# Up-projection pairs as seven block products, with the four weight sums of a pair on GpSimd

## The chip, the cores and the metric

One core of one Trainium2 chip runs the whole program. The metric is the time of one execution on the device, in microseconds (us). Times of parts come from one profiled execution.

## What is computed

The reference is two layers of a decoder trunk over 1024 tokens and 16 learned ones, T = 1040. The part that the change touches is the gated MLP with a causal convolution, `_conv_ffn`:

```python
u = x @ w_up
u = sum(conv_w[CONV_WIDTH - 1 - j] * _shift(u, j) for j in range(CONV_WIDTH)) + conv_b
gate, val = jnp.split(u, 2, axis=-1)
return (jax.nn.silu(gate) * val) @ w_down
```

Here x has 1024 features, w_up is 1024 x 5632 (2816 gate and 2816 value columns), and w_down is 2816 x 1024. The result is added to alpha times the residual and normalised.

## The kernel before, in words

Activations lie transposed: 128 features on the partitions, tokens along the free axis, padded to TP = 1044 = 3 x 348. Every float32 operand of a matrix product is split in two parts, a rounded high part and the rest as a low part, and a product is three passes: high x high, high x low, low x high (`product`, L198 to L210). Each layer is a row of phases, each with its own semaphores: input projections, the latent attention (L877), the recurrent branch, and one long phase (L2294) that holds the merging of the branches, the output projection, the first normalisation, the up-projection, the down-projection and the second normalisation.

**Up-projection.** The 5632 columns are 22 pairs p, each of 128 gate columns ("g") and 128 value columns ("v"). A half is one `product` over eight k tiles, three passes and three column blocks: 72 multiplications of 128x128 by 348 columns, 144 a pair, into banks 0 to 2 (g) or 3 to 5 (v) of PSUM. Pair 0 is made by `two_products` (L212), k tile by k tile, as the normalisation hands over h_hi (ScalarE) and h_lo (VectorE). The weights of a half (1024 x 128, 512 KB) come by one DMA of SyncE (SP) into w_raw[u % 2]; GpSimd (POOL) makes the high part and the low part (`split_unit`, L248 to L256). The second half's weights of pair 1, "early", are split long before.

After a half, ScalarE copies it from PSUM to up (L2773) and makes the convolution's first tap with its bias in cv (L2777); VectorE adds the other two taps with two scalar_tensor_tensor operations (L2932 and L2934, named t1 and t0); ScalarE applies SiLU to the gate (L2782); VectorE multiplies gate and value (L2940, "f"), and SP stores f in DRAM (L2433). In pair 0 ScalarE also scales the eight rows of acc, the residual (L2763).

**Down-projection.** It already uses seven block products in the place of eight (Winograd's form of Strassen's scheme): w_down and f are cut into 2 x 2 blocks, the products 1, 5, 6, 7, 3, 4, 2 (`ORDER`) run one after the other, each for four blocks of 128 outputs, as 28 units of 66 multiplications of 260 columns (L2603). The sums of w_down's blocks are made by GpSimd during the first pairs of the up-projection (`weight_sums`, L2514 to L2526: four operations of 128x512 for each of eleven k), and stored in DRAM. The unit's weights come into one of three slots; ScalarE makes the high part (L2787), GpSimd the low part (L2553). The pieces of f come into a ring; ScalarE and VectorE split them (L2805, L2946). VectorE adds each unit's result to acc (L2969).

**What sets the order.** Each engine runs its own list of instructions in the order in which the code issues them, and waits for semaphores on the way. A `Steps` object gives every step a name and a count; `wait_ge(x.sem, x.of(0, "name"))` waits for that step. So an instruction that waits holds up everything behind it on its engine. SP's DMAs are such a list too.

```python
with pool.Fori(0, KD - 1) as i:
    for s in range(2):
        split_unit(pool, i * 2 + (2 + s), s, i + 2, m_loaded, m_hi_done, m_split, (m_used.sem, m_used.of(i * 2 + (1 + s))), RT * P)
```

GpSimd's list in the merging stage, above, shows splits of 128x512, the size of the new weight pieces.

## Time and profile before

| what | value |
|---|---|
| runs | 3903.97, 3908.56, 3909.49 us; median 3908.56 |
| profiled execution, its own time | 3908.2 us |
| its span | 3906.4 us, mean granted clock of TensorE 0.989 |
| busy share of the span | PE 96%, weight loads 87%, VectorE (DVE) 55%, ScalarE (ACT) 31%, GpSimd (POOL) 29% |
| chain that ended last, largest lines | L207 (all `product` calls) 16%, L2603 5%, the rest under 1% each |

How to read it: the busy shares are means over stages of different kinds. The chain is followed back from the last instruction, and covers the last quarter of the span, which is most of the second layer's last phase. A group's mean mixes calls made alone and beside other engines. A line of a timeline gives start, duration, engine, line, operation, output and inputs; an engine's idle time before it and who ended it stand in brackets.

### The profile page before, as it was taken

The numbers are of one execution on the slowest core, as the hardware profiler recorded it, in microseconds if no ns is written. First come the engines' busy times: TensorE is split into PE (matmuls) and PEld (weight loads), VectorE is DVE, ScalarE is ACT, GpSimd is POOL, SyncE is SP. The second block draws the span as 40 slices with busy tenths as digits, with TensorE's granted clock in tenths as the row PEclk, the third lists the DMA queues.
The fourth block names the chain that finished last, engine by engine and source line by source line (L and its number), as shares of the span: only waits on it lengthen the run. The fifth ranks groups of instructions, "written<-read, shape, count | busy, mean of one in ns | idle before, by whom it ended". The sixth has DMA issues, their size and how long they took to land. (4 is left out here: it accounts for less than half of the span.)

```text
span 3906.4 us, 67634 instructions
## 1 busy us (share of the span) xinstructions
PE 3739.1 (96%) x28923; PEld 3399.9 (87%) x28923; DVE 2147.9 (55%) x2581; ACT 1194.4 (31%) x1681; POOL 1139.4 (29%) x520
## 2 busy tenths in 40 slices
PE   6998999999999999999999999999999999999998
PEld 6566989987998999999985679888879899999997
DVE  2254447565577554466533544585655765544675
ACT  4254124223114222233333530441231232222334
POOL 4000420000354773334400014000014367633341
PEclk9999999999999999999999999999999999999999
DMA  5420245422423442253324213463324135422532
GB/s 113 125 70 26 76 148 182 132 77 83 126 60 108 157 149 79 66 202 120 87 66 110 56 36 105 146 197 95 80 93 127 60 119 161 132 66 88 189 124 73
DMA packets 468185, 420.76 MB, mean 108 GB/s; under 512 B 104443, under 2 KB 396503, under 8 KB 467911
## 3 DMA queue, kind: packets, MB, share of 16 engines
q1 hardware_dynamic: 447656, 364.99, 31.4%
q10 hardware_dynamic: 20255, 51.78, 3.6%
q8 instruction: 213, 3.49, 0.4%
q14 instruction: 61, 0.50, 0.0%
HBM read 288.21 MB, written 128.50 MB: 107 GB/s over the span
## 5 line engine op out<-in xcount | busy, mean ns | idle before, releaser
L253 POOL TENSOR_TENSOR w_hi<-w_raw,consts 128x1024 fp32r<-128x1024 f32 (+1 forms) x158 | 275.8, 1745 | 2039.2 <-PE psum L207 1050.3
L207 PE MATMUL psum<-h_hi,w_hi 128*128 128x348 f32 x3552 | 764.1, 324 | 6.5 <-SPq L1144 4.4
L207 PE MATMUL psum<-h_lo,w_hi 128*128 128x348 f32 x3552 | 758.6, 322 | 0.0
L207 PE MATMUL psum<-h_hi,w_lo 128*128 128x348 f32 x3552 | 757.2, 322 | 0.0
L207 PEld LDWEIGHTS psum<-h_hi,w_hi 128*128 128x128 f32 x3552 | 600.1, 189 | 12.7 <-ACT lat_sq L746 4.9
L207 PEld LDWEIGHTS psum<-h_lo,w_hi 128*128 128x128 f32 x3552 | 602.4, 188 | 0.0
L207 PEld LDWEIGHTS psum<-h_hi,w_lo 128*128 128x128 f32 x3552 | 598.6, 188 | 0.0
L255 POOL TENSOR_TENSOR w_lo<-w_raw,w_hi 128x1024 fp32r<-128x1024 f32 (+1 forms) x158 | 402.9, 2550 | 12.4
L2932 DVE SCALAR_TENSOR_TENSOR cv_g<-up_g,vecs,cv_g 128x1044 f32<-128x1044 f32 x44 | 111.4, 2531 | 190.4 <-ACT cv_g L2777 190.4
L946 PE MATMUL psum<-kh,qh 96*116 96x512 f32 (+6 forms) x480 | 167.5, 463 | 4.5 <-SPq L903 4.5
L2773 ACT ACTIVATE up_v<-psum 128x1044 f32<-128x1044 f32 x44 | 46.0, 1046 | 372.5 <-PE psum L207 372.5
L1223 DVE TENSOR_TENSOR diff<-raw_p 128x1044 f32<-128x1044 f32 x28 | 51.4, 1836 | 186.4 <-ACT raw_p L1211 145.9
L2773 ACT ACTIVATE up_g<-psum 128x1044 f32<-128x1044 f32 x44 | 46.0, 1046 | 343.5 <-PE psum L207 333.3
L2969 DVE TENSOR_TENSOR acc<-acc,psum 128x520 f32<-128x520 f32 x112 | 72.5, 689 | 139.6 <-PE psum L2603 139.4
L1869 DVE TENSOR_TENSOR am<-psum,pair_mask 104x416 f32<-104x416 f32 x160 | 87.1, 586 | 104.1 <-PE psum L1715 104.0
L2932 DVE SCALAR_TENSOR_TENSOR cv_v<-up_v,vecs,cv_v 128x1044 f32<-128x1044 f32 x22 | 72.8, 3310 | 128.7 <-ACT cv_v L2777 128.7
L2932 DVE SCALAR_TENSOR_TENSOR cv_last<-up_v,vecs,cv_last 128x1044 f32<-128x1044 f32 x22 | 70.7, 3211 | 127.5 <-ACT cv_last L2777 127.5
L960 PE MATMUL psum<-ident,pr 116*116 116x116 f32 (+1 forms) x720 | 102.9, 270 | 31.3 <-ACT prt L1032 19.5
L960 PEld LDWEIGHTS psum<-ident,pr 116*116 116x116 f32 (+1 forms) x720 | 74.3, 137 | 65.3 <-ACT prt L1032 35.6
L946 PEld LDWEIGHTS psum<-kh,qh 96*116 96x116 f32 (+1 forms) x480 | 77.1, 184 | 57.9 <-issue 52.1
L1019 ACT ACTIVATE pr<-psum,nmax 116x116 f32<-116x116 f32 (+5 forms) x144 | 107.1, 745 | 63.2 <-DVE nmax L1063 61.9
L1032 ACT ACTIVATE prt<-psum 116x464 f32<-116x464 f32 (+5 forms) x200 | 87.9, 461 | 101.2 <-PE psum L960 100.6
(468 smaller groups left out, 7337.3 us busy)
## 6 DMA issues: line engine op xcount, KB each, us to landing
w_raw<-in_w_up SPq DMA_DIRECT2D x86, 512.0 KB
w_raw<-in_w_in SPq DMA_DIRECT2D x68, 512.0 KB
wsum<-in_w_down SPq DMA_DIRECT2D x88, 256.0 KB, 3.7
wsum_scratch<-wsum SPq DMA_DIRECT2D x22, 1024.0 KB, 5.1
gate_scratch<-gst ACTq DMA_DIRECT2D x32, 522.0 KB, 2.8
gbuf<-gate_scratch SPq DMA_DIRECT2D x32, 522.0 KB, 3.5
prep_scratch<-prep ACTq DMA_DIRECT2D x8, 2080.0 KB
pc<-prep_scratch SPq DMA_DIRECT2D x20, 832.0 KB, 4.5
```

The source lines that it names most:

```text
L207: last = nc.tensor.matmul(bank[:, n, :], w(k), x(k)[:, nrange(n)], start=(k == 0 and q == 0), stop=(k == kt - 1 and q == 2))
L253: nc.gpsimd.tensor_tensor(w_hi[s][:, 0:width], w_raw[s][:, 0:width], consts[:, 4:5].broadcast_to([P, width]), ALU.mult).then_inc(hi_done.s ...
L255: nc.gpsimd.tensor_tensor(w_lo[s][:, 0:width], w_raw[s][:, 0:width], w_hi[s][:, 0:width], ALU.subtract).then_inc(split.sem, 1)
L946: last = nc.tensor.matmul(score_view(e, c, min(c + 512, n), width(i)), qh[g % 2][e][:, i * QB:end_of(i)], kh[g % 2][e][:, c:min(c + 512, n ...
L960: last = nc.tensor.transpose(psum[0:width(c), 6 + n % 2, (c % 4) * QB:(c % 4) * QB + width(i)], pr[e][0:width(i), c * QB:end_of(c)], ident ...
L1019: acts.did(nc.scalar.activation(pr[e][0:rows, 0:n], score_view(e, 0, n, rows), ACT.Exp, bias=nmax[e][0:rows, :], accum_out=rsum[t % 2][0:r ...
L1032: flip_copy(act, lambda o, x: nc.scalar.activation(o, x, ACT.Copy), acts, t, e, q, blocks)
L1223: me.did(nc.vector.tensor_tensor(d[rows, :], raw[rows, 0:TP], raw[rows, 1:TP + 1], ALU.subtract), names[0])
L1869: dves.did(tt(am[c % 3][:, h, :], psum[0:CH, B_AT + h % 2, 0:4 * CH], pair_mask[:, :], ALU.mult), f"am{c}_{h}")
L2773: acts.did(nc.scalar.activation(up[x_, tile][:, 2:TP + 2].rearrange("p (b n) -> p b n", b=NB), pset[col], ACT.Copy), f"r{x_}{p}")
L2932: dves.did(stt(c[:, :], t[:, 1:TP + 1], vecs[:, at + 2 * FT:at + 2 * FT + 1], c[:, :], ALU.mult, ALU.add), f"t1{x_}{p}")
L2969: ddn.did(nc.vector.tensor_tensor(t, t, psum[:, b:b + 2, 0:TQ], ALU.add), f"d{i}_{j}_{q}")
```

## The change

Pairs 0 and 1 stay as they were. Pairs 2 to 21 are made by seven block products. The matrix of a pair's weights is cut into 2 x 2 blocks: gate or value columns by the lower or upper 512 features; the activations into 2 x 2: features by first or second 520 tokens. Each product is 128 columns by 512 features by 520 tokens: 4 k tiles, three passes, two banks of 260 columns (`block_product`). For a pair:

- SP loads the gate columns into raw_g and the value columns into raw_v, one buffer of each. raw_g of pair p + 1 waits for the low half of A12 of pair p, raw_v for the low half of A22.
- GpSimd makes the sums S1 to S4 (128x512 each), then the seven low halves in the order A11, S2, A12, S1, S3, S4, A22. ScalarE makes the seven high halves; each waits for the product of the pair before that uses the same buffer. In the kernel before GpSimd made two high and two low halves of 128x1024 a pair.
- TensorE runs P1, P6, P2, P5, P7, P3, P4; P2, P3 and P4 add to what P1, P5 and P7 left in PSUM after these were copied or summed out.
- ScalarE copies out R1 (after P1) and C11 (after P2), VectorE makes U2, R5, C22, C12 and C21 (one operand in PSUM, 128x520). Then the taps, now with all three from SBUF, SiLU and the product, 1040 columns wide.

The sums of the activations' blocks (four tensors t1 to t4, 16 operations of 128x520, then high and low halves) are made once a layer, during pairs 0 and 1, from the normalised rows in acc. Their space and that of the weight pieces comes from buffers that were free or from acc itself, which is stored in DRAM as its rows are done and read back during the last pair and after it (acc_back); the eight scalings of acc move behind that. The sums of w_down move to the attention's phase, still on GpSimd, with their loads and stores on SP there. At the start of the down-projection the banks and the order of the loads change: the first pieces of f are loaded after P5 of the last pair, slot b after f of the last pair, xq and yq one unit later.

```diff
+                def wsum_store(k):
+                    sp.wait_ge(sums.sem, sums.of(0, f"s4_{k}"))
+                    sp.dma_start(wsum_d[:, :, :, k, :].rearrange("q j p n -> p (q j) n"),
...
+                wsum_load(0)
+                wsum_load(1)
                 for g in range(RT):
+                    for k in (range(0, 3), range(3, 7), range(7, KF), range(0))[g]:
+                        wsum_store(k)
+                        if k + 2 < KF:
+                            wsum_load(k + 2)
                     if g + 2 < RT:
                         load_heads(g + 2)
                     store_pair(g)
...
                 pool.wait_ge(next_in, 32)
                 for u in range(2):
                     split_next(pool, u, next_hi, next_lo)
+                sums.give(pool)
+                for k in range(KF):
+                    weight_sums(k)
...
+        NCONV = 2
+        BACK_FIRST, BACK_LAST = (0, 4, 7, 1, 5), (2, 3, 6)
+        WP = MF * P
+        A11, S2, A12, S1, S3, S4, A22 = range(7)
+        PRODUCTS = ("P1", "P6", "P2", "P5", "P7", "P3", "P4")
+        piece_hi_w = place("piece_hi_w", [P, 7, WP], F32R, mid_at)
+        piece_lo_w = place("piece_lo_w", [P, 7, WP], F32R, mid_at + 7 * 4 * WP)
...
+        raw_g = place("raw_g", [P, 2, WP], F32, w_at)
+        raw_v = place("raw_v", [P, 2, WP], F32, w_at + 4096)
+        sum1, sum2, sum4 = (place(f"sum{n}", [P, WP], F32, w_at + 8192 + 2048 * i) for i, n in enumerate((1, 2, 4)))
...
+        weight_piece = {A11: raw_g[:, 0, :], A12: raw_g[:, 1, :], S3: raw_v[:, 0, :], A22: raw_v[:, 1, :],
+                        S1: sum1[:, :], S2: sum2[:, :], S4: sum4[:, :]}
...
+                def raw_gate(p):
+                    if p == NCONV:
+                        sp.wait_ge(split.sem, split.of(3))
...
+                        sp.wait_ge(w_los.sem, w_los.of(0, f"{A12}_{p - 1}"))
+                        sp.wait_ge(ssum.sem, ssum.of(0, f"S4_{p - 1}"))
+                    sp.dma_start(raw_g[:, :, :].rearrange("p a (k n) -> p (a k) n", n=P), up_source(2 * p)).then_inc(raw_g_in, 16)
+
+                def raw_value(p):
+                    if p > NCONV:
+                        sp.wait_ge(w_los.sem, w_los.of(0, f"{A22}_{p - 1}"))
+                    sp.dma_start(raw_v[:, :, :].rearrange("p a (k n) -> p (a k) n", n=P), up_source(2 * p + 1)).then_inc(raw_v_in, 16)
 
...
+                for k in range(KD):
+                    sp.wait_ge(n1.dve.sem, n1.dve.of(0, f"n{k}"))
+                    sp.dma_start(acc_d[k], acc[:, k, :]).then_inc(acc_out, 16)
+                raw_gate(NCONV)
+                raw_value(NCONV)
+                f_store(0)
+                for p in FAST:
+                    if p < LAST:
+                        raw_gate(p + 1)
+                        raw_value(p + 1)
+                    else:
+                        down_unit(1)
+                        down_unit(0)
+                    f_store(p - 1)
+                def acc_back(k):
+                    sp.dma_start(acc[:, k, :], acc_d[k]).then_inc(acc_in[0 if k in BACK_FIRST else 1], 16)
+                sp.wait_ge(pes.sem, pes.of(0, f"P2_{LAST}"))
+                acc_back(0)
...
+                sp.dma_start(raws_b[:, :, :], quarter(5, 6, 0, 0)).then_inc(ring_in[0], 16)
+                acc_back(4)
+                sp.wait_ge(f_out[0], 16 * (FT // 2))
+                acc_back(7)
+                sp.wait_ge(pes.sem, pes.of(0, f"P7_{LAST}"))
+                acc_back(1)
+                sp.wait_ge(pes.sem, pes.of(0, f"P3_{LAST}"))
+                sp.dma_start(raws_c[:, :, :], quarter(6, KF, 0, 0)).then_inc(ring_in[1], 16)
+                acc_back(5)
+                sp.wait_ge(pes.sem, pes.of(0, f"P4_{LAST}"))
+                for k in BACK_LAST:
+                    acc_back(k)
                 down_unit(2)
...
+                def weight_sum(p, n):
+                    tt = nc.gpsimd.tensor_tensor
+                    if n == 1:
+                        if p == NCONV:
+                            pool.wait_ge(pes.sem, pes.of(0, "g0"))
+                        pool.wait_ge(raw_v_in, 16 * (p - NCONV + 1))
+                        if p > NCONV:
+                            pool.wait_ge(w_los.sem, w_los.of(0, f"{S1}_{p - 1}"))
+                        ins = tt(sum1[:, :], raw_v[:, 0, :], raw_v[:, 1, :], ALU.add)
...
+                    ssum.did(ins, f"S{n}_{p}")
+
...
+                w_los.give(pool)
+                ssum.give(pool)
+                split_unit(pool, 0, 0, 1, loaded, hi_done, split, (m_used.sem, m_used.of(3 * KD - 1)))
+                pool.wait_ge(n1.dve.sem, n1.dve.of(0, f"d{KD - 1}"))
+                split_unit(pool, 1, 1, 1, loaded, hi_done, split, (m_used.sem, m_used.of(3 * KD)))
+                split_unit(pool, 2, 1, 2, loaded, hi_done, split, (pes.sem, pes.of(0, "v0")))
+                for p in FAST:
+                    for n in range(1, 5):
+                        weight_sum(p, n)
+                    for q in range(7):
+                        pool.wait_ge(w_his.sem, w_his.of(0, f"{q}_{p}"))
+                        w_los.did(nc.gpsimd.tensor_tensor(piece_lo_w[:, q, :], weight_piece[q], piece_hi_w[:, q, :], ALU.subtract), f"{q}_{p}")
...
+                def block_product(p, q, bank, hi, lo, more, free, ready=None):
+
+                    pe.wait_ge(w_los.sem, w_los.of(0, f"{q}_{p}"))
+                    pe.wait_ge(*free)
+                    for k in range(MF):
...
+                        w_h, w_l_ = (t[:, q, k * P:(k + 1) * P] for t in (piece_hi_w, piece_lo_w))
+                        for n, (w, x_) in enumerate(((w_h, hi), (w_h, lo), (w_l_, hi))):
+                            for c in range(2):
+                                last = nc.tensor.matmul(psum[:, bank + c, 0:TQ], w, x_(k)[:, c * TQ:(c + 1) * TQ], start=(not more and k == 0 and n == 0),
+                                                        stop=(k == MF - 1 and n == 2), skip_group_check=True)
+                    pes.did(last, f"{PRODUCTS[q]}_{p}")
...
+                def fast_products(p):
+
+                    first = p == NCONV
+                    block_product(p, A11, 0, *h_block(0, 0), False, (acts.sem, acts.of(0, "cg1")) if first else (eva.sem, eva.of(0, f"C11_{p - 1}")))
+                    block_product(p, S2, 2, *t_block(2), False, (acts.sem, acts.of(0, "cv1")) if first else (evd.sem, evd.of(0, f"U2_{p - 1}")), 2)
+                    block_product(p, A12, 0, *h_block(1, 0), True, (eva.sem, eva.of(0, f"R1_{p}")))
+                    block_product(p, S1, 4, *t_block(1), False, (acts.sem, acts.of(0, "cv1")) if first else (evd.sem, evd.of(0, f"C12_{p - 1}")), 1)
+                    block_product(p, S3, 6, *t_block(3), False, (acts.sem, acts.of(0, "cv1")) if first else (evd.sem, evd.of(0, f"C21_{p - 1}")), 3)
+                    block_product(p, S4, 4, *h_block(1, 1), True, (evd.sem, evd.of(0, f"R5_{p}")))
+                    block_product(p, A22, 6, *t_block(4), True, (evd.sem, evd.of(0, f"C22_{p}")), 4)
...
+                def region_free(act):
+
+                    act.wait_ge(tsum.sem, tsum.of(0, f"4_{MF - 1}"))
+                    act.wait_ge(acc_out, 16 * KD)
+                    act.wait_ge(n1.dve.sem, n1.dve.of(0, f"lo{KD - 1}"))
...
+                taken(0, "g")
+                taken(0, "v")
+                gated(0)
+                t_high(3)
+                t_high(2)
+                taken(1, "g")
+                weight_high(NCONV, A11)
+                weight_high(NCONV, S2)
+                t_high(1)
+                weight_high(NCONV, A12)
+                weight_high(NCONV, S1)
+                gated(1)
+                weight_high(NCONV, S3)
+                weight_high(NCONV, S4)
+                t_high(4)
+                weight_high(NCONV, A22)
+                taken(1, "v")
+                for p in FAST:
+                    first_out(p)
+                    gate_out_(p)
+                    if p < LAST:
+                        for q in (A11, S2, A12, S1, S3):
+                            weight_high(p + 1, q)
+                        fast_tap(p, "g")
+                        weight_high(p + 1, S4)
+                        fast_tap(p, "v")
+                        weight_high(p + 1, A22)
                         gated(p)
...
+                slot_high(0)
+                for k in range(6):
+                    piece_high(0, k)
+                fast_tap(LAST, "g")
+                slot_high(1)
+                fast_tap(LAST, "v")
...
+                def block_sum(p, name):
+
+                    uv0, uv1, ug1 = (two(row(p, x_)[:, 2 + c * TD:2 + (c + 1) * TD]) for x_, c in (("uv", 0), ("uv", 1), ("ug", 1)))
+                    bank, other, out, after_ = {"U2": (2, uv0, uv0, "P6"), "R5": (4, uv0, uv1, "P5"), "C22": (6, uv1, uv1, "P7"),
+                                                "C12": (4, uv0, ug1, "P3"), "C21": (6, uv0, uv0, "P4")}[name]
+                    dve.wait_ge(pes.sem, pes.of(0, f"{after_}_{p}"))
...
+                    evd.did(nc.vector.tensor_tensor(out, psum[:, bank:bank + 2, 0:TQ], other, ALU.add), f"{name}_{p}")
...
+                for n in (1, 3):
+                    for k in range(MF):
+                        token_sum(n, k)
+                conv(0, "g")
+                for n in (2, 4):
+                    for k in range(MF):
+                        token_sum(n, k)
+                conv(0, "v")
+                product_of(0)
+                dve.wait_ge(pes.sem, pes.of(0, "g0"))
+                nc.vector.memset(row(NCONV, "ug")[:, 0:2], 0.0).then_inc(pads, 1)
+                token_low(2)
+                token_low(1)
+                conv(1, "g")
+                token_low(3)
+                token_low(4)
+                conv(1, "v")
+                product_of(1)
+                for p in FAST:
+                    block_sum(p, "U2")
+                    block_sum(p, "R5")
+                    block_sum(p, "C22")
```

## Rows read from the trace of the kernel before

**Rows 1.** Windows, layer 2: up-projection, down-projection's start; PE, PEld, DVE, ACT, POOL, clock, DMA, GB/s
```profile
3145.10:3626.20 481.10, 481.10 (x3026) 481.10 (x3026) 256.58 (x113) 126.86 (x124) 275.73 (x127) 1.00 0.37 117
3626.20:3666.50 40.30, 31.59 (x265) 31.39 (x263) 25.09 (x25) 14.17 (x20) 12.16 (x4) 0.95 0.87 301
```
**Rows 2.** Chain that ended last, layer 2: start us, us, what
```profile
2995.12 4.76 DMA w_raw<-in_w_out
...
3145.10 481.06 PE psum L207 x3024
...
3647.44 14.35 DMA slot_a_raw<-wsum_scratch
```
**Rows 3.** Windows, as in rows 1: up-projection, down-projection, after its stop
```profile
3200.00:3300.00 100.00, 100.00 (x630) 100.00 (x630) 56.87 (x23) 23.27 (x22) 77.47 (x36) 1.00 0.51 164
3700.00:3720.00 20.00, 20.00 (x169) 20.00 (x169) 9.06 (x16) 5.22 (x6) 9.69 (x3) 1.00 0.31 105
3666.50:3673.20 6.70, 6.70 (x33) 6.70 (x34) 6.70 (x12) 2.27 (x3) 0.77 (x1) 0.55 0.83 324
```
**Rows 4.** Timeline of GpSimd in one pair: start us, us, instruction
```profile
3238.86 2.41 POOL L255 TENSOR_TENSOR w_lo<-w_raw,w_hi 128x1024 fp32r<-128x1024 f32 x1
3241.23 2.29 POOL L2520 TENSOR_TENSOR wsum<-wsum 128x512 f32<-128x512 f32 x1
3243.60 2.18 POOL L2522 TENSOR_TENSOR wsum<-wsum 128x512 f32<-128x512 f32 x1
...
3248.11 1.29 POOL L2526 TENSOR_TENSOR wsum<-wsum 128x512 f32<-128x512 f32 x1
3249.36 1.90 POOL L253 TENSOR_TENSOR w_hi<-w_raw,consts 128x1024 fp32r<-128x1024 f32 x1
```
**Rows 5.** Timeline of VectorE in the same pair, and a later tap alone
```profile
3238.96 3.41 DVE L2932 SCALAR_TENSOR_TENSOR cv_v<-up_v,vecs,cv_v 128x1044 f32<-128x1044 f32 x1 [6.17 <-ACT cv_v L2777]
3242.41 2.22 DVE L2934 SCALAR_TENSOR_TENSOR cv_v<-up_v,vecs,cv_v 128x1044 f32<-128x1044 f32 x1
...
3471.47 1.31 DVE L2934 SCALAR_TENSOR_TENSOR cv_v<-up_v,vecs,cv_v 128x1044 f32<-128x1044 f32 x1
```
**Rows 6.** Timeline of both engines in the merging stage
```profile
2919.86 1.04 POOL L253 TENSOR_TENSOR w_hi<-w_raw,consts 128x512 fp32r<-128x512 f32 x1 [2.78 <-PE psum L207]
...
2919.94 1.25 DVE L2885 TENSOR_TENSOR z<-psum,gbuf 128x1044 f32 x1 [3.98 <-PE psum L207]
...
2920.98 1.30 POOL L255 TENSOR_TENSOR w_lo<-w_raw,w_hi 128x512 fp32r<-128x512 f32 x1
...
2921.11 2.27 DVE L2881 TENSOR_TENSOR x_lo<-mt,x_hi 128x1044 f32 x1
```
**Rows 7.** Groups of instructions: busy us, mean ns, idle before
```profile
L2969 DVE TENSOR_TENSOR acc<-acc,psum 128x520 f32<-128x520 f32 x112 | 72.5, 689 | 139.6 <-PE psum L2603 139.4
...
L2763 ACT ACTIVATE acc<-acc,ab 128x1044 f32<-128x1044 f32 x16 | 17.1, 1172 | 0.0
```
**Rows 8.** Timeline of SyncE, issue of a lone weight load
```profile
3470.36 0.37 SPq L246 DMA_DIRECT2D w_raw<-in_w_up  x1
```
**Rows 9.** Windows, as in rows 1, of the stretch in which that load moves
```profile
3470.90:3473.30 2.40, 2.40 (x18) 2.40 (x17) 2.26 (x3) 0.00 (x0) 0.00 (x0) 1.00 0.70 207
```
**Rows 10.** Timeline of ScalarE, end of the up-projection
```profile
3618.05 2.75 ACT L2805 ACTIVATE ring_a_hi<-ring_a_raw 128x520 fp32r<-128x520 f32 x5
```
**Rows 11.** Timeline of VectorE, product of pair 0
```profile
3157.63 1.88 DVE L2940 TENSOR_TENSOR cv_v<-cv_v,cv_g 128x1044 f32<-128x1044 f32 x1 [3.60 <-ACT cv_g L2782]
```
**Rows 12.** Waits of TensorE, layer 2: us in total, times, longest
```profile
PE psum L2603 <- POOL slot_a_lo L2553: 8.7, 1, 8.7
```
**Rows 13.** Windows, as in rows 1, of the attention, layer 1
```profile
181.50:378.00 196.50, 174.92 (x1487) 116.90 (x1488) 105.41 (x276) 107.67 (x280) 8.49 (x4) 1.00 0.20 52
...
207.60:216.40 8.80, 8.19 (x64) 5.05 (x60) 5.80 (x12) 5.00 (x13) 8.49 (x4) 1.00 0.01 2
```
**Rows 14.** Timeline of VectorE in the attention
```profile
214.89 1.57 DVE L1083 COPY rb<-rinv 116x128 f32<-116x128 f32 x1
```

More of the change, by code:

```diff
@@ L154, in build @@
     w_raw = [after(f"w_raw{i}", [P, 1024]) for i in range(2)]
-    w_hi = [after(f"w_hi{i}", [P, 1024], F32R) for i in range(2)]
-    w_lo = [after(f"w_lo{i}", [P, 1024], F32R) for i in range(2)]
+    w_hi, w_lo = [], []
+    for i in range(2):
+        w_hi.append(after(f"w_hi{i}", [P, 1024], F32R))
+        w_lo.append(after(f"w_lo{i}", [P, 1024], F32R))
     w_end = cursor[0]
@@ L829, in layer @@
         spread = [after(f"spread{p}", [P, QB]) for p in range(2)]
+        wsum = [after(f"wsum{i}", [P, 4, MF * P]) for i in range(2)]
         assert cursor[0] <= pair_at
@@ L881, in layer @@
             next_in, next_hi, next_lo = sm[13:16]
+            wsum_in, wsum_out = sm[16:18], sm[18:20]
+            sums = Steps(sm[20], [f"{n}{k}" for k in range(KF) for n in ("s1_", "s3_", "s2_", "s4_")])
+            w_dn = a["w_down"][l]
             def score_view(e, lo, hi, rows):
@@ L1992, in layer @@
-        up = {(x_, i): after(f"up_{x_}{i}", [P, TP + 2]) for i in range(2) for x_ in "gv"}
-        cv = {(x_, i): cv_last if (x_, i) == ("v", 1) else after(f"cv_{x_}{i}", [P, TP]) for i in range(2) for x_ in "gv"}
-        lsq_end = cursor[0]
+        db = after("db", [P, MF])
+        assert cursor[0] <= TOP, (cursor[0], TOP)
+        NCONV = 2
[3 more added lines that the diff above has]
+        PRODUCTS = ("P1", "P6", "P2", "P5", "P7", "P3", "P4")
@@ new lines, in layer, with row @@
+        row_first = rows("first", t_at[1][0], t_at[1][0] + ROW, t_at[4][0], t_at[4][0] + ROW)
+        row_second = rows("second", low_row[0], acc_row, low_row[2], low_row[1])
+        row_even = {"ug": place("ug_row", [P, TP + 2], F32, w_row[0]), "cg": place("cg_row", [P, TP], F32, w_row[1]),
+                    "uv": row_second["ug"], "cv": row_second["cg"]}
+        row_odd = {"ug": row_even["ug"], "cg": row_even["cg"], "uv": row_second["uv"], "cv": row_second["cv"]}
+        def row(p, x_):
+            return (row_first if p == 0 else row_second if p == 1 else (row_even, row_odd)[p % 2])[x_]
@@ L1996, in layer @@
+        lsq = [place(f"lsq{i}", [P, TP], F32, TOP + ROW * i) for i in range(2)]
+        lsq_end = TOP + 2 * ROW
         PAIR = 4 * TD
@@ L2422, in wsum_store @@
[L2422 to L2429 removed]
+                    load_unit(sp, n, u % 2, loaded, split, [(kview(KD), up_source(u))])
@@ L2766, in _, with tap @@
                 slot_hi.give(act)
+                eva.give(act)
+                w_his.give(act)
+                this.give(act)
+                def tap(p, x_, src, view):
+                    at = V_CW + "gv".index(x_) * FT + p
+                    acts.did(nc.scalar.activation(view(row(p, "c" + x_)), src, ACT.Identity,
+                                                  scale=vecs[:, at + 4 * FT:at + 4 * FT + 1], bias=vecs[:, at + 6 * FT:at + 6 * FT + 1]), f"c{x_}{p}")
                 def taken(p, x_):
-                    col, tile = "gv".index(x_), p % 2
+                    bank = pset["gv".index(x_)]
@@ new lines, in first_out, with gate_out_ @@
+                def first_out(p):
+                    act.wait_ge(pes.sem, pes.of(0, f"P1_{p}"))
+                    act.wait_ge(dves.sem, dves.of(0, f"t0v{p - 2}" if p > NCONV else "t0g1"))
+                    eva.did(nc.scalar.activation(two(row(p, "uv")[:, 2:2 + TD]), psum[:, 0:2, 0:TQ], ACT.Copy), f"R1_{p}")
+                def gate_out_(p):
+                    act.wait_ge(pes.sem, pes.of(0, f"P2_{p}"))
+                    if p > NCONV:
+                        act.wait_ge(dves.sem, dves.of(0, f"t0g{p - 1}"))
+                    eva.did(nc.scalar.activation(two(row(p, "ug")[:, 2:2 + TD]), psum[:, 0:2, 0:TQ], ACT.Copy), f"C11_{p}")
@@ new lines, in _, with tap @@
+                tlos.give(dve)
+                evd.give(dve)
+                for p, x_ in ((0, "ug"), (0, "uv"), (1, "ug"), (1, "uv")):
+                    nc.vector.memset(row(p, x_)[:, 0:2], 0.0).then_inc(pads, 1)
+                nc.vector.tensor_tensor(db[:, :], vecs[:, V_L1B + MF:V_L1B + KD], vecs[:, V_L1B:V_L1B + MF], ALU.subtract).then_inc(pads, 1)
+                dve.wait_ge(pads, 5)
+                def tap(p, x_, n):
+                    c, t, at = row(p, "c" + x_)[:, 0:T], row(p, "u" + x_), V_CW + "gv".index(x_) * FT + p
+                    if n:
+                        dve.wait_ge(acts.sem, acts.of(0, f"c{x_}{p}"))
+                    else:
+                        dve.wait_ge(dves.sem, dves.of(0, f"t1{x_}{p}"))
+                    dves.did(stt(c, t[:, n:T + n], vecs[:, at + 2 * n * FT:at + 2 * n * FT + 1], c, ALU.mult, ALU.add), f"t{n}{x_}{p}")
```

387 lines of the change are left out of this document (217 added, 170 removed).

## The prediction

> **What bounds the kernel now.** I read the page's share of busy time first (TensorE 96%, the others 29 to 55%), then one table by stage for the second layer, then the chain that ended last, then single engines in one pair. In the up-projection TensorE is busy for all of its 481.1 us at clock 1.00, GpSimd for 276 and VectorE for 257 [rows 1]. The chain runs through that stage on TensorE alone, as 3024 multiplications in 481.06 us [rows 2]; these are the last 21 of 22 pairs, so a pair takes 22.91 us. The first layer shows the same stage. Nothing but fewer TensorE cycles can shorten it, as long as the other engines keep up with a shorter pair. That condition is the question here.
>
> **TensorE's part.** At full clock 100 us hold 630 multiplications of 348 columns, 158.7 ns each, and 20 us hold 169 of the 260-column ones of the down-projection, 118.3 ns each [rows 3]. A pair was 144 of the first; pairs 2 to 21 become 7 products of 4 x 3 x 2 = 24 of the second, 168 x 118.3 = 19.88 us, one product 2.84. The gain is 22.91 - 19.88 = 3.03 us a pair, 20 pairs, two layers: 121 us, if TensorE never waits.
>
> **GpSimd's part.** A fast pair puts 11 operations of 128x512 on GpSimd: four sums (S1 to S4) and seven low halves. Alone, such an operation takes 1.29 us, and the next starts 1.25 us after its start (3248.11 to 3249.36) [rows 4]. Beside VectorE it takes 2.2 to 2.3. In rows 4 and 5 the two engines alternate: the low half ends at 3241.27, the tap that had begun at 3238.96 ends at 3242.37, 1.10 later; the sum that had begun at 3241.23 ends at 3243.52, 1.15 later; the next tap at 3244.63, 1.11 later [rows 4, 5]. So a tap or a gate product (two operands in SBUF) does not run beside a GpSimd operation, it stands in line, and costs GpSimd's run 1.1 us. With one operand in PSUM it does not: z took 1.25 us beside a GpSimd operation that took its usual 1.04, and 112 sums from PSUM took 0.69 on the mean, though low halves run in that stage too [rows 6, 7]. The low half right after z, 128x512, took 1.30 while VectorE's x_lo waited for it and took 2.27 [rows 6]. The new block sums (U2, R5, C22, C12, C21) are of this kind and cost GpSimd nothing.
>
> The Trainium skill, "SBUF — State Buffer", section "Who interferes with whom", has a rule for this: a VectorE instruction with two SBUF inputs and a GpSimd instruction that reads SBUF exclude one another on a shared port, and the first one holds it for its whole instruction. By that a tap would cost the line its full 1.31 us, and the sum below would be some 23 us larger (13 pairs x 2 layers x 4.5 x 0.2). The rows agree that one waits, but show 1.10 to 1.11; the sum goes by the rows.
>
> Now the order. raw_value(p+1) waits for the low half of A22 of pair p, GpSimd's last operation of that pair, and S1 of pair p+1, GpSimd's first, waits for that load. So GpSimd stands still for one load in every pair. A lone 512 KB load of w_up, issued at 3470.36, has moved its bytes (207 GB/s x 2.4 us) by 3473.3: 2.9 us [rows 8, 9]; the one in the chain, beside other transfers, took 4.76 [rows 2]. Those are the ends; I take 2.9, since only one other load and one 520 KB store share the pair; 0.1 for the semaphores. The loop is 11 x 1.25 + 0.3 (three sums that wait for the one before: 0.08 each [rows 4]) + 3.0 = 17.05 us, plus 1.1 for each of the five VectorE operations (four taps, one product) that falls in the run and not in the load: 20.35 with three, 21.45 with four, 22.55 with five. TensorE needs 19.88. **So GpSimd's loop, not TensorE, sets the pair**, unless at most two collide.
>
> It does not bind at once. A11 of the next pair is ready about 3.0 + 5 x 1.25 + 0.3 + 2 x 1.1 = 11.8 us after raw_value is issued, and may be ready 19.88 us into the pair, so raw_value may be issued up to 8 us into it. It starts at about 2 to 3 (A22's high half follows C21 and the v tap, 0.7 + 1.2 + 0.6 us [rows 7, 10]), and slips by what the loop with three or four is over 19.88, 0.5 to 1.6 us, say 0.8, a pair. I take seven pairs at 19.88 and thirteen at 22.0, midway between four and five: 425.2 us for twenty pairs, against 458.2. Gain 33.0 a layer, **66 in all**.
>
> **VectorE and ScalarE.** VectorE in a pair: five block sums of 0.69, four taps of 1.3 when alone [rows 5], a product of 1.25 (as z), 9.9 us; with every one of the five standing in line (2.3) 15. Its longest chain, P3's end to the next P3 (C12, ScalarE tap, t1g, C21, t0g, t1v, t0v, f, U2, R5), is 4 x 0.69 + 1.2 + 5 x 1.3 to 2.3 + P3's 2.84 = 13.3 to 18.3 us, under 19.88. ScalarE: seven high halves of 0.55 (five pieces of 520 took 2.75 [rows 10]), two taps, SiLU and two evacuations, 8.5 us. Neither binds.
>
> **The start of the fast pairs.** P6 of pair 2 uses bank 3 and waits for v1's tap on ScalarE, which stands behind everything else of that queue. After f0 (now done at 3159.5 [rows 11]; the new sums on VectorE delay it by about 4.8 us, eight of 0.6, less the 3.6 for which it waited, as ScalarE had eight acc rows ahead of its SiLU) come rg1, cg1, A11, S2 and four pieces of t1 (5.6 us); low t1 and two taps on VectorE (3.3 to 5.3); SiLU, S3, S4, four pieces of t4, A22 and the two of v1 (7.3). That is 3177 to 3179; P1 ends at 3145.1 + 22.91 + 2.84 = 3170.9. TensorE waits 6 to 8 us; I take 8. After the stop at the start of the down-projection 6.7 us went at a granted clock of 0.55, 33 multiplications where 57 fit: 2.8 us [rows 3]. So 11 us a layer; bounds 0 (another order of arrivals) and 15.
>
> **The start of the down-projection.** Before, TensorE stopped there for 8.7 us for one weight [rows 12], whose load took 14.35 us [rows 2] among others (301 GB/s [rows 1]). Now acc (4.3 MB) comes back through the same stretch, the first pieces are loaded only after P5 of the last pair, and slot b waits for f of the last pair; in exchange xq and yq come one unit later. I cost about 1.5 us for the first pieces, 4.4 for the second unit (slot_high(1) stands behind a tap) and 3.9 for the third: 9.8 against 8.7, +1 a layer; bounds -9 and +15.
>
> **The attention.** The 44 sums of w_down move there: 55 us of GpSimd in a 196.5 us stage in which it works 8.5 us, with 22 MB more to move where 52 GB/s move now [rows 13]. SP issues wsum_store ahead of load_heads, for heads two groups later. One VectorE operation there is hit: the copy rb of 116x128 took 1.57 beside GpSimd [rows 14]; about 10 of 36 would be, at most 1.3 each: 0 to 13 us. In the 8.8 us that GpSimd worked TensorE stayed 93% busy, against 89% in the whole stage [rows 13]. I take 2. What leaves the up stage with these sums is no TensorE time. The stores of acc (4.3 MB) lie beside pairs 0 and 1; the memset and the sum for db are under 0.1 us.
>
> **Sum.** The profiled execution took 3908.2 us (span 3906.4), 0.4 under the median 3908.56. 3908.2 - 66 + 2 x (11 + 1 + 2) = **3870 us**.
>
> **Rivals.**
> A second way is *TensorE-bound throughout*: only two VectorE operations collide, as f and t0v fall in the load. For it: 17.05 + 2.2 = 19.25 < 19.88, and VectorE's chain follows P3 and P4 while the load follows shortly after. Against it: t1g, C21 and t0g come when the last low halves are due, and hold them up. 3908.2 - 121 + 28 = 3815.
>
> *The loop eats more than the gain* (slower): five collisions from the first fast pair, and a load slowed by raw_gate and the f store. 22.55 with 2.9 us, 23.5 with 3.9. 20 x 2 x (22.55 - 22.91) + 28 = +14, 3922; with 23.5, 3960. It decides from a mean loop of 22.2 us, where 40 x 0.7 equals the 28 of the edges. For it: slip goes one way, and a late GpSimd meets all five.
>
> *Nothing to see*: a mean pair near 22.2, or edges at their upper bounds with the forecast's loop; 3900 to 3916.
>
> The Trainium skill, "GPSIMD Engine Reference", section "4.1 Engine selection", sends elementwise sums to VectorE and calls GpSimd about twice as slow with two inputs. The rows agree (1.29 us for 512 against 0.69 for 520 columns [rows 7]); by the rule the four sums on VectorE would shorten a loop of 22.0 by some 2.4 us to below TensorE's 19.88, and give the second way's time. This change has them on the dearer engine, so the forecast does not move.
>
> **Numbers.** Forecast 0.45, TensorE-bound 0.22, slower 0.23, nothing 0.10. About 0.2%, 8 us, is what a measurement of this kernel tells from no change. The forecast's own tail over 3900 is small: faster 0.66, same 0.10, slower 0.24. The range takes the TensorE-bound case with its edges a little better, and the slower case up to the middle: 3810 to 3942. The likeliest case alone is 3845 to 3895.
>
> **What would show it.** A pair on TensorE at 19.9 us first and about 22 later; TensorE idle ahead of P1 or P6 with a GpSimd low half as releaser; GpSimd waiting for raw_value about 3 us in each pair; 128x512 operations of 1.3 and 2.3 us; a stop of about 8 us ahead of the first P6, released by ScalarE. Wrong, if all twenty pairs take 19.9, if pairs exceed 22.9, if block sums stretch beside GpSimd, or if the attention grows by over 5 us.

## The result, and the profile after

The changed kernel takes 3942.7 us (median; 3939.2 to 3945.0), the kernel before 3909.0 on the same chip: ratio 1.0086, 95% interval 1.0068 to 1.0103. It is slower by 34 us, where 39 us less was forecast; the range ended at 3942. The profiled execution took 3945.0 us, its span is 3943.2. One execution of the kernel with the sums on VectorE, below, ran at a granted clock of 0.843 and took 4073.7 us; it is left out of that kernel's time.

First the page of the changed kernel: busy shares, the shares of the chain that ended last by engine, and the two loads of a pair with their median time to landing.

```profile
PE 3676.7 (93%) x29883; PEld 3328.8 (84%) x29883; DVE 2252.7 (57%) x2849; ACT 1334.0 (34%) x1993; POOL 1453.5 (37%) x800
...
PE 12%; POOL 8%; DMA 3%; DVE 2%; issue 1%; ACT 1%; POOLq 0%; SPq 0%; DVEq 0%; ACTq 0%
...
raw_g<-in_w_up SPq DMA_DIRECT2D x40, 512.0 KB, 3.9
raw_v<-in_w_up SPq DMA_DIRECT2D x40, 512.0 KB, 4.4
```

GpSimd works 37% of the span, and yet it and a DMA have 11% of the span in the chain that ended last; before, the chain ran through this stage on TensorE alone [rows 2]. A low share of the whole says nothing of a stage. So the stages, as windows (columns as in rows 1): for each layer the first fast pair, the next ones, the remaining ones, TensorE's stop behind them; last the attention.

```profile
1244.10:1279.20 35.10, 23.13 (x168) 22.96 (x169) 24.24 (x22) 14.77 (x24) 21.86 (x17) 0.81 0.19 60
1279.20:1359.70 80.50, 80.50 (x674) 80.50 (x674) 49.55 (x41) 33.38 (x48) 62.20 (x41) 1.00 0.23 73
1359.70:1712.90 353.20, 318.73 (x2523) 315.56 (x2521) 195.87 (x150) 121.09 (x174) 278.13 (x161) 0.96 0.23 73
1712.90:1717.60 4.70, 0.00 (x0) 0.02 (x1) 0.83 (x2) 1.50 (x3) 1.14 (x1) 0.82 1.04 401
3187.30:3219.80 32.50, 21.62 (x170) 21.43 (x169) 23.10 (x22) 12.47 (x19) 19.53 (x15) 0.84 0.21 66
3219.80:3280.40 60.60, 60.60 (x506) 60.49 (x506) 35.89 (x31) 25.19 (x36) 44.41 (x31) 1.00 0.22 71
3280.40:3654.70 374.30, 338.72 (x2690) 335.34 (x2688) 208.99 (x160) 128.72 (x186) 293.74 (x170) 0.96 0.23 70
3654.70:3663.00 8.30, 0.00 (x0) 0.01 (x1) 0.82 (x2) 1.95 (x4) 3.15 (x1) 0.70 1.04 402
178.60:375.10 196.50, 176.37 (x1486) 117.36 (x1486) 111.70 (x274) 108.45 (x280) 64.23 (x48) 0.99 0.57 168
```

A pair is 168 multiplications. In the second window four pairs take 80.5 us, 20.13 each, and TensorE is busy throughout. Then the pair lengthens: fifteen pairs in 353.2 us (layer 1), sixteen in 374.3 (layer 2), some 23.5 each, with TensorE idle for a tenth of the time. Before, a pair took 22.91. With pair 1, which is made as before, the 21 pairs of a layer take 492.6 and 490.4 us, against 481.1 [rows 1]. In the attention GpSimd now works 64 us of the 196.5 and DMA moves 168 GB/s instead of 52 [rows 13]; from its first product to its last it takes 195.0 us in layer 1, before 193.4.

What follows calls GpSimd's work from one load of raw_v to the next its loop. Why 23.5: the chain of waits in layer 2 (start us, us, what), one pair of it.

```profile
3409.74 4.26 DMA raw_v<-in_w_up
3414.01 0.07 issue
3414.07 1.29 POOL sum L2622
...
3415.53 1.30 POOL sum L2628
...
3416.90 1.30 POOL raw_v L2631
3418.20 1.24 POOL sum L2636
3419.43 8.04 POOL piece_lo_w L2651 x5
3427.48 2.16 issue
3429.64 3.54 POOL piece_lo_w L2651 x2
...
3433.20 4.52 DMA raw_v<-in_w_up
```

From one raw_v load to the next there are 23.46 us without a gap: the load 4.3, the four sums 5.4, the low halves 13.8 (GpSimd's timeline below shows a low half running in the 2.16 of "issue" too). That timeline shows what the low halves cost, and beside it stands VectorE's.

```profile
3414.07 1.28 POOL L2622 TENSOR_TENSOR sum<-raw_v 128x512 f32<-128x512 f32 x1 [4.36 <-DMA raw_v<-in_w_up]
...
3420.61 2.31 POOL L2651 TENSOR_TENSOR piece_lo_w<-sum,piece_hi_w 128x512 fp32r<-128x512 f32 x1
3422.88 2.30 POOL L2651 TENSOR_TENSOR piece_lo_w<-raw_g,piece_hi_w 128x512 fp32r<-128x512 f32 x1
...
3427.39 2.29 POOL L2651 TENSOR_TENSOR piece_lo_w<-raw_v,piece_hi_w 128x512 fp32r<-128x512 f32 x1
3429.64 2.29 POOL L2651 TENSOR_TENSOR piece_lo_w<-sum,piece_hi_w 128x512 fp32r<-128x512 f32 x1
3431.89 1.29 POOL L2651 TENSOR_TENSOR piece_lo_w<-raw_v,piece_hi_w 128x512 fp32r<-128x512 f32 x1
```

```profile
3420.23 1.53 DVE L3153 SCALAR_TENSOR_TENSOR cg_row<-ug_row,vecs,cg_row 128x1040 f32<-128x1040 f32 x1 [3.20 <-ACT cg_row L2906]
3421.68 0.69 DVE L3203 TENSOR_TENSOR uv_second<-psum,uv_second 128x520 f32<-128x520 f32 x1
...
3423.94 4.58 DVE L3153 SCALAR_TENSOR_TENSOR cv_second<-uv_second,vecs,cv_second 128x1040 f32<-128x1040 f32 x2
3428.63 2.15 DVE L3163 TENSOR_TENSOR cv_second<-cv_second,cg_row 128x1040 f32<-128x1040 f32 x1
```

Five low halves take 2.3 us instead of 1.29, each in turn with one of VectorE's five operations with two SBUF operands; the next one starts 2.26 after its start instead of 1.25, so a turn costs 1.01. The block sum from PSUM keeps its 0.69 in the middle of it. Now the same engines in an early pair of layer 1.

```profile
1318.79 1.29 POOL L2651 TENSOR_TENSOR piece_lo_w<-sum,piece_hi_w 128x512 fp32r<-128x512 f32 x1
1320.04 2.29 POOL L2651 TENSOR_TENSOR piece_lo_w<-raw_v,piece_hi_w 128x512 fp32r<-128x512 f32 x1
1322.30 2.30 POOL L2651 TENSOR_TENSOR piece_lo_w<-sum,piece_hi_w 128x512 fp32r<-128x512 f32 x1
1324.55 2.29 POOL L2651 TENSOR_TENSOR piece_lo_w<-raw_v,piece_hi_w 128x512 fp32r<-128x512 f32 x1
1330.80 1.29 POOL L2622 TENSOR_TENSOR sum<-raw_v 128x512 f32<-128x512 f32 x1 [3.96 <-DMA raw_v<-in_w_up]
```

Three turns only: the gate product (1328.05, 1.24 us) falls into the load. This loop began with the sum at 1309.68 and ends at 1330.80: 21.12 us, 1 us over TensorE's 20.13. GpSimd comes 1 us later with each pair, until its line meets all five turns and the f store is issued 0.4 us behind the load instead of 2.4; then it needs 23.5.

### The profile page after: what moved, and what is told of

Same layout as the page of the kernel before. It is cut to its first block and busy times, and to the rows that moved or that the text cites. A ratio compares the mean times of both kernels' runs of the same rounds, so it can differ in the third digit from the quotient of the medians.

```text
span 3943.2 us, 71296 instructions
## 1 busy us (share of the span) xinstructions
PE 3676.7 (93%) x29883; PEld 3328.8 (84%) x29883; DVE 2252.7 (57%) x2849; ACT 1334.0 (34%) x1993; POOL 1453.5 (37%) x800
## 5 line engine op out<-in xcount | busy, mean ns | idle before, releaser
L213 PE MATMUL psum<-h_hi,w_hi 128*128 128x348 f32 x1632 | 354.5, 326 | 6.7 <-SPq L1189 4.6
L213 PE MATMUL psum<-h_lo,w_hi 128*128 128x348 f32 x1632 | 349.5, 323 | 0.0
L213 PE MATMUL psum<-h_hi,w_lo 128*128 128x348 f32 x1632 | 348.4, 322 | 0.0
L213 PEld LDWEIGHTS psum<-h_hi,w_hi 128*128 128x128 f32 x1632 | 276.5, 189 | 13.1 <-SPq L1189 5.1
L2692 PE MATMUL psum<-t_hi,piece_hi_w 128*128 128x260 f32 x1280 | 260.9, 285 | 22.8 <-POOL piece_lo_w L2651 22.8
L213 PEld LDWEIGHTS psum<-h_lo,w_hi 128*128 128x128 f32 x1632 | 277.7, 189 | 0.0
L213 PEld LDWEIGHTS psum<-h_hi,w_lo 128*128 128x128 f32 x1632 | 275.7, 189 | 0.0
L2692 PE MATMUL psum<-t_lo,piece_hi_w 128*128 128x260 f32 x1280 | 259.9, 285 | 0.0
L2651 POOL TENSOR_TENSOR piece_lo_w<-sum,piece_hi_w 128x512 fp32r<-128x512 f32 x120 | 257.1, 2143 | 5.9 <-ACT piece_hi_w L2962 5.9
L2692 PE MATMUL psum<-t_hi,piece_lo_w 128*128 128x260 f32 x1280 | 258.7, 284 | 0.0
```

The costliest lines, as they stand in the source:

```text
L213: last = nc.tensor.matmul(bank[:, n, :], w(k), x(k)[:, nrange(n)], start=(k == 0 and q == 0), stop=(k == kt - 1 and q == 2))
L2651: w_los.did(nc.gpsimd.tensor_tensor(piece_lo_w[:, q, :], weight_piece[q], piece_hi_w[:, q, :], ALU.subtract), f"{q}_{p}")
L2692: last = nc.tensor.matmul(psum[:, bank + c, 0:TQ], w, x_(k)[:, c * TQ:(c + 1) * TQ], start=(not more and k == 0 and n == 0), stop=(k == MF ...
```

## Experiments

All are edits of the changed kernel; ratios are to the kernel before, so the changed kernel's 1.0086 is what to hold them against (0.1% is 3.9 us).

**The store away from the load.** On SP's queue:

```
 raw_gate(p + 1)
+if p > NCONV:
+    f_store(p - 2)
 raw_value(p + 1)
-f_store(p - 1)
...
```

> The changed kernel with one move on SP's queue: each f store is issued ahead of the next raw_value wait but one (behind raw_gate, eight microseconds before the next raw_v load) and no longer right behind the raw_v load. The GpSimd-loop theory (a pair is 4.4 us of raw_v load, 5.3 us of sums and 13.8 us of low halves in line, 23.5 us) with the load slowed by the store beside it: the load falls from 4.4 to 3.0 to 3.3 us, the pair from 23.5 to about 22.3, some 32 bound pairs x 1.2 = 38 us less, about 3905 us. If the load is slow by itself: it stays at 4.4 and the time at 3943. If VectorE's chain or TensorE sets the pair: the load may fall, and the time stays at 3943.

Measured 3934.3 us, ratio 1.0055 (1.0039 to 1.0072), 12 us less and not 38. The page gives raw_v 3.8 us to landing instead of 4.4, the late pairs take 23.0. So the store costs 0.4 to 0.5 us, and most of the load's excess over my 2.9 is the load itself. Windows of this run show where it goes (the load is issued at 3405.03; columns as before, GB/s last), with GpSimd's wait for it.

```profile
3405.40:3405.80 0.40, 0.40 (x5) 0.40 (x5) 0.00 (x0) 0.00 (x0) 0.00 (x0) 1.00 0.00 0
3405.80:3406.20 0.40, 0.40 (x6) 0.40 (x5) 0.00 (x0) 0.00 (x0) 0.00 (x0) 1.00 0.08 22
...
3407.80:3408.20 0.40, 0.40 (x5) 0.40 (x5) 0.12 (x1) 0.00 (x0) 0.00 (x0) 1.00 0.70 209
3408.20:3408.60 0.40, 0.40 (x6) 0.40 (x5) 0.00 (x0) 0.00 (x0) 0.00 (x0) 1.00 0.09 26
```

```profile
3408.94 1.29 POOL L2625 TENSOR_TENSOR sum<-raw_v 128x512 f32<-128x512 f32 x1 [3.94 <-DMA raw_v<-in_w_up]
```

The first bytes move 0.8 us after the issue, the last ones by 3.6 us after it, the sum starts at 3.9. The lone load of the kernel before, issued at 3470.36, has such a tail too.

```profile
3473.30:3473.50 0.20, 0.20 (x3) 0.20 (x3) 0.20 (x1) 0.00 (x0) 0.00 (x0) 1.00 0.39 110
3473.50:3473.90 0.40, 0.40 (x4) 0.40 (x3) 0.40 (x1) 0.00 (x0) 0.00 (x0) 1.00 0.04 12
```

It still moved 110 GB/s behind the 3473.3 at which [rows 9] ended and I took it as done; no sum waited for it, so how long a waiting instruction would have stood still cannot be read from it.

**One low half ahead of the sums.** In GpSimd's list (`weight_low` is the wait and the subtraction that make one low half):

```
 for p in FAST:
+    if p > NCONV:
+        weight_low(p, A11)
     for n in range(1, 5):
         weight_sum(p, n)
     for q in range(7):
-        weight_low(p, q)
+        if q != A11 or p == NCONV:
+            weight_low(p, q)
```

> The changed kernel with the low half of A11 ahead of the four sums in GpSimd's list (it needs raw_g alone, which has landed by then), so that it runs while GpSimd waits for raw_v. GpSimd-loop theory: one 128x512 operation, 1.25 us, leaves the line; pair 23.5 to 22.25, some 32 pairs x 1.25 = 40 us less, about 3903 us. If VectorE's chain or TensorE sets the pair, or if GpSimd's loop is bound by something other than the order of its list: no change, 3943.

Measured 3871.1 us, ratio 0.9894 (0.9878 to 0.9911): 75 us less, nearly twice the 40. The two layers tell why (windows of the twenty fast pairs, layer 1, layer 2).

```profile
1249.20:1667.00 417.80, 405.54 (x3360) 405.16 (x3360) 264.37 (x211) 169.78 (x246) 333.69 (x217) 0.98 0.26 84
3142.00:3588.80 446.80, 414.86 (x3360) 411.70 (x3360) 271.18 (x211) 168.11 (x246) 360.56 (x216) 0.97 0.24 74
```

In layer 1 the loop with three turns is now 21.1 - 1.25 = 19.9 us, under 20.13: it never slips, and all pairs behind the first stay at TensorE's 20.13. In layer 2 it begins the same way; then one load lands in 4.6 us instead of 3.8, and the sum behind it comes late:

```profile
3228.03 1.29 POOL L2622 TENSOR_TENSOR sum<-raw_v 128x512 f32<-128x512 f32 x1 [0.46 <-DMA raw_v<-in_w_up]
```

The pair before had no such wait. From there the slip grows, and the late pairs take 22.3. What 1.25 us are worth hangs on the side of 20.13 on which the loop lies.

**The sums on VectorE, or cut short on GpSimd.** The first moves them (GpSimd makes those of pair 2 alone):

```
 block_sum(p, "C22")
+if p < LAST:
+    for n in range(1, 5):
+        weight_sum(p + 1, n, dve, nc.vector.tensor_tensor)
 block_sum(p, "C12")
```

> The changed kernel with the four sums of pairs 3 to 21 on VectorE, behind its block sum C22 (the first fast pair's stay on GpSimd). GpSimd-loop theory: GpSimd's line is then load 4.4 + two sums 1.4 + a high half 0.6 + six low halves 7.5 + five turns of VectorE 5 = 18.9 us, under TensorE's 19.9; the pair becomes 19.9 to 20.5, some 33 pairs x 3.0 to 3.6 us less, 3825 to 3845 us. If VectorE then binds (its chain from P3 to P3, 18.3 us with every tap in line, grows by 2.6): pair 21, about 3860. If GpSimd's sums were not what cost the time: 3930 to 3945.

Measured 3840.6 us, ratio 0.9822 (0.9802 to 0.9841): by the ratios 103 us less than the changed kernel. One of its sums on VectorE:

```profile
3385.96 0.68 DVE L2455 TENSOR_TENSOR sum<-raw_v 128x512 f32<-128x512 f32 x1
```

The other kernel leaves them on GpSimd, 16 columns wide:

```
+W = WP if p == NCONV else 16
-ins = tt(sum1[:, :], raw_v[:, 0, :], raw_v[:, 1, :], ALU.add)
+ins = tt(sum1[:, 0:W], raw_v[:, 0, 0:W], raw_v[:, 1, 0:W], ALU.add)
...
```

> The changed kernel with the four sums of pairs 3 to 21 cut to 16 of 512 columns on GpSimd (the rest of the sums is left out, so four of the seven products of a pair take old numbers), every wait kept. GpSimd-loop theory: 23.5 less 4 x about 1.15 = 18.9 us, under TensorE's 19.9; the pair becomes 19.9 to 20.5, 3825 to 3845 us, and what lies over 20 products of TensorE's time shows the edges. Beside the run with the sums on VectorE: a difference is what VectorE's share of them costs. If the sums cost nothing where they stand: 3930 to 3945.

Measured 3830.7 us, ratio 0.9798 (0.9782 to 0.9815). In both, the fast pairs of a layer take 416.9 to 418.1 us, so VectorE's share costs nothing that shows there. What separates the two profiled executions lies outside the fast pairs, and the two intervals overlap.

**The turns of VectorE.** Its taps and product in the fast pairs are cut to 16 columns:

```
+W = T if p < NCONV else 16
-dves.did(stt(c, t[:, n:T + n], ...
+dves.did(stt(c, t[:, n:W + n], ...
```

> The changed kernel with VectorE's four taps and its gate product of pairs 2 to 21 cut to 16 of 1040 columns (the rest of the convolution and of the product is left out), every wait kept. GpSimd-loop theory: the five turns of about 1.0 us each leave GpSimd's line, which is then 4.4 + 5.3 + 8.8 = 18.5 us, under TensorE's 20.13 (the pair seen where nothing waits); no low half of 2.29 is left, no pair is longer than 20.2, 3825 to 3845 us. If the low halves are slow because of something else (ScalarE's high halves, transfers): they stay at 2.29 and the pair at 23.5, about 3943.

Measured 3819.9 us, ratio 0.9770 (0.9752 to 0.9788). The groups of low halves, by source, have the mean ns of one behind the busy time: 1315, 1310 and 1306, where the changed kernel has 2143 for the first.

```profile
L2651 POOL TENSOR_TENSOR piece_lo_w<-sum,piece_hi_w 128x512 fp32r<-128x512 f32 x120 | 157.8, 1315 | 5.3 <-ACT piece_hi_w L2962 4.7
```

Without VectorE's operations the low halves are not slow, so neither ScalarE nor the transfers make them so; every pair behind the first is at 20.13 (416.9 and 415.6 us for the twenty).

**The load's size.** Half of raw_v is loaded, for pairs 3 to 21:

```
-sp.dma_start(raw_v[:, :, :].rearrange("p a (k n) -> p (a k) n", n=P), up_source(2 * p + 1))
+sp.dma_start(raw_v[:, 0, :].rearrange("p (k n) -> p k n", n=P), up_source(2 * p + 1)[:, 0:MF, :])
```

> The changed kernel with only the first half of raw_v (256 KB of 512) loaded for pairs 3 to 21 (the A22 half keeps its old numbers), so the load that GpSimd waits for is shorter and nothing else is changed. It asks whether the step of the prediction that failed is the load's size. Threshold theory: with three turns of VectorE in the line the loop is 21.1 us with a load of 3.96 and slips 1 us a pair against TensorE's 20.13, until all five turns are in it (23.5 us); with a load of about 3.0 the loop with three turns is 20.1 to 20.2 and hardly slips, so most pairs stay at 20.13 and 1 us of load is worth far more than 1 us a bound pair: 3835 to 3880 us. If the saving is merely proportional (pair 23.5 to 22.3 in the bound pairs): 3900 to 3908.

Measured 3856.6 us, ratio 0.9843 (0.9814 to 0.9872), with runs from 3837.5 to 3860.9. The twenty pairs take 417.1 us in layer 1, all behind the first at 20.1 to 20.2, and 433.3 in layer 2, where the slip comes after the eleventh.

```profile
1256.10:1673.20 417.10, 404.92 (x3360) 404.48 (x3360) 251.50 (x211) 172.30 (x247) 332.04 (x216) 0.99 0.22 72
3137.10:3570.40 433.30, 410.12 (x3360) 407.99 (x3360) 259.47 (x211) 169.81 (x246) 342.21 (x216) 0.98 0.20 64
```

95 us for part of a load: the threshold, not the proportion. GpSimd's wait for the load is now about 2.9 to 3.1 us in most pairs, what the forecast had taken; the second line below is the wait at which layer 2 begins to slip.

```profile
1440.53 1.30 POOL L2625 TENSOR_TENSOR sum<-raw_v 128x512 f32<-128x512 f32 x1 [2.94 <-DMA raw_v<-in_w_up]
...
3342.92 1.28 POOL L2625 TENSOR_TENSOR sum<-raw_v 128x512 f32<-128x512 f32 x1 [4.41 <-DMA raw_v<-in_w_up]
```

**The stop ahead of the first P6.** ScalarE's work on v1 stands earlier:

```
 t_high(1)
+taken(1, "v")
 weight_high(NCONV, A12)
...
 weight_high(NCONV, A22)
-taken(1, "v")
```

> The changed kernel with the evacuation and tap of v1 on ScalarE moved ahead of the high halves of A12, S1, S3, S4, A22 and of t4 (it freed the banks of the first P6 last). If TensorE's stop ahead of the first P6 (10.9 to 11.9 us) is paid in full: it falls to 3 to 6 us, 6 to 8 us a layer, about 3928 us. GpSimd-loop theory: the pairs after it are paced by GpSimd, whose first loop is no earlier, so TensorE waits later for what it does not wait there: 0 to 6 us in all, 3937 to 3943, and the slow pairs begin earlier in the stage.

Measured 3946.7 us, ratio 1.0087 (1.0071 to 1.0104): nothing, though the first pair falls from 35.1 and 32.5 to 28.1 and 29.2 us. TensorE's stop ahead of P6 is gone, and one of 5.3 and 5.8 us ahead of P2, for ScalarE's copy of R1, is left. The pairs behind reach 23.5 two pairs earlier. Where GpSimd sets the pace, time won for TensorE is waited away.

**Order alone, with all sums on GpSimd.** In one run both low halves that need raw_g only go ahead of the sums (and A12's high half ahead of S2's on ScalarE), and the f store goes away from the load as in the first experiment:

```
+if p > NCONV:
+    weight_low(p, A11)
+    weight_low(p, A12)
 for n in range(1, 5):
     weight_sum(p, n)
...
```

> The changed kernel with the low halves of A11 and A12 ahead of the four sums on GpSimd (ScalarE's high half of A12 ahead of S2's as well), and the f store moved away from the raw_v load. All sums stay on GpSimd. GpSimd-loop theory: line with five turns 3.9 + 5.3 + 5 x 1.25 + 5 x 1.0 = 20.5 us, with three turns 18.5, TensorE's 20.13; a GpSimd that is late loses at most 0.4 us a pair, one that is early does not slip; 3830 to 3850 us, level with the sums on VectorE. If sums on GpSimd are too dear wherever they stand: a pair over 21 us in most of the stage, over 3870.

Measured 3838.5 us, ratio 0.9805 (0.9785 to 0.9825), level with the sums on VectorE. What each of these moves is worth in this run is not told apart. Both layers hold 20.13:

```profile
1252.40:1669.50 417.10, 405.95 (x3362) 405.55 (x3360) 263.27 (x211) 169.52 (x241) 331.46 (x215) 0.98 0.27 84
3142.00:3558.80 416.80, 404.61 (x3360) 404.21 (x3360) 264.25 (x211) 171.83 (x246) 333.60 (x217) 0.99 0.27 84
```

**Both places with v1 early.** The edits are those above, put together.

> The kernel with the low halves of A11 and A12 ahead of the sums and the store moved away, and with v1's evacuation and tap early on ScalarE too. Where GpSimd set the pace the early tap was worth nothing; here TensorE sets it, and the stop ahead of the first P6 is paid in full. GpSimd-loop theory: the first fast period falls from 34 to 28 or 29 us as it did in the run with the early tap alone, 5 to 6 us a layer, about 3827 us, and the pairs stay at 20.13. If the early tap is worth nothing here either: 3838.

> The kernel with the sums of pairs 3 to 21 on VectorE, and with v1's evacuation and tap early on ScalarE. As in the run beside it: 5 to 6 us a layer less than with the sums on VectorE alone, about 3830 us. It sets the two places of the sums side by side where neither engine binds: within 0.2% of the other run if where the sums stand no longer matters, slower by 5 us and more if VectorE's share of them costs something at the edges.

Measured 3823.9 us, ratio 0.9789 (0.9774 to 0.9803), with the sums on GpSimd, and 3829.0, 0.9793 (0.9780 to 0.9806), on VectorE. The twenty pairs take 411.3 and 412.5 us in the first, 412.4 in both layers of the second: 4.3 to 5.8 us a layer less than without the early tap, which is 6 to 11 us in the times, about as expected, though the intervals with and without it overlap. Both beat the kernel before by 2.1% (1.9 to 2.3%), and between them there is no difference that can be measured.

## Why the prediction was wrong, step by step

**TensorE's part** was right but for a small size. A pair where nothing waits takes 20.13 us, not 19.88; the 169 of [rows 3] count those cut by the window's ends. That is 0.25 x 40 = 10 us at most. The kernels of the experiments in which TensorE sets the pace take 3820 to 3841, against 3815 for that rival.

**GpSimd's part** is the step that failed, in "I take 2.9". In the two pairs above the load that GpSimd waits for takes 3.96 us where the f store is issued 2.4 us behind it, and 4.36 where it is issued 0.4 behind. [Rows 9] gave a mean over 2.4 us, 497 KB of 524; I took the end of that window for the end of the load, and 0.1 us for all that lies between it and the start of the sum. The bound of 4.76 from [rows 2], a load with its waiting consumer, was the nearer row. With 3.96 the loop with three turns is 21.1 instead of 20.35 us and slips from the first pairs, by 1 us a pair and not 0.8; the late loop is the forecast's 17.05 with 1.4 more of load and five turns of 1.01, not 4.5 of 1.10: 23.5 instead of 22.0. "Seven pairs at 19.88" were five in layer 1 and four in layer 2, the first one included. The forecast's own sign of being wrong, pairs over 22.9, came. In us: without the stops at their start, the twenty pairs take 453.6 and 454.8 instead of 425.2, 58 of the 75 between 3870 and the profiled 3945; the start of the fast pairs adds 5 and that of the down-projection 12 to what was forecast, and the attention takes 2 off. That a load of the forecast's length would have kept most pairs at TensorE's pace is shown by the run with half a load: all of layer 1 and eleven pairs of layer 2, 3857 us in all. That this comes so near to 3870 is in part luck, as more pairs than seven stayed and the edges cost more.

The collisions were read rightly: they take turns, a turn costs less than the whole VectorE operation (1.01 us where the product alone takes 1.24), and sums from PSUM cost nothing. The Trainium skill, "SBUF — State Buffer", section "Who interferes with whom", has the lock held for a whole instruction; the trace agrees that one waits for the other, but not that it waits for the whole length.

**The rival that came true** is "the loop eats more than the gain", with its 23.5 us. Its 3960 had all twenty pairs bound; four or five a layer were not, some 30 us less, but the edges took 43 us and not 28, and the profiled execution took 3945. That these two errors partly cancel is luck. Its "a late GpSimd meets all five" is what the two timelines show. The rule of the Trainium skill, "GPSIMD Engine Reference", section "4.1 Engine selection", that sums belong on VectorE, spoke against this change, and the trace agrees with its factor (0.68 us against 1.29). What it warns of came to 103 us; but the run that only changes the order of work shows that it is their place in a line behind a load, not the engine alone, that costs it.

**VectorE and ScalarE**: right, neither sets the pace, and with the sums on VectorE they don't either.

**The start of the fast pairs**: 8 us of stop were forecast, for v1's tap on ScalarE; there were 11.9 and 10.9, and the first pair took 15.0 and 12.4 us more than 20.13, against 11. The timeline of TensorE puts that stop down to a low half:

```profile
3201.25 0.77 PE L2692 MATMUL psum<-t_hi,piece_hi_w 128*128 128x260 f32 x2 [10.88 <-POOL piece_lo_w L2651]
```

but P6 waits for S2's low half, long done, and for v1's tap on ScalarE, which ends just then:

```profile
3199.95 1.21 ACT L2906 ACTIVATE cv_second<-psum,vecs 128x1044 f32<-128x1044 f32 x1
```

Moving the tap removed that stop, so the cause was right, though the stop was put 3 to 4 us too small; and the term could not be won back in this kernel, since a bound loop swallows what is saved there.

**The start of the down-projection** cost 5.2 and 8.4 us from the last product to the norm behind the stage, not 1; within its bounds. TensorE stops for 4.9 and 8.5 us for the first pieces, with DMA at 401 GB/s, where 1.5 were forecast, then for 0.7 and 0.6 for the second unit's weight (forecast 4.4), and for 5.9 and 6.4 for the third's in slot b (forecast 3.9). The places were right, the sizes not. **The attention** cost 1.7 us in layer 1 and nothing in layer 2, against 2 each. What is left of the 37 us between the two spans, some 1, lies in other stages.

## What to carry to other kernels

When a load stands in an engine's serial loop, take its price from issue to the first instruction that waited for it, and compare the loop with the bound next to it: within 1 us of that bound, a slip that brings further collisions turns a small error into tens of microseconds. Then look in the in-order list for work that doesn't need the load, and put it ahead of the wait; here such changes of order (together with the store's) gave all that moving the sums to the faster engine gave. Time saved for an engine that waits for the pacing loop is worth nothing until that loop no longer sets the pace.
